# Position-bias tables stored four times in DRAM, and strips read from four copies

**Trace summary.** The page is one execution under the profiler, slowest core; times in us unless marked ns, Lnnn a source line. Parts: engine busy times, 40 slices in busy tenths (PEclk is TensorE's granted clock), DMA queues, the critical chain, the costliest instruction groups (busy, mean ns, idle before and its releaser), DMA issues.

```text
span 415.8 us, 7808 instructions; the slowest of 8 cores (408.0 to 415.8 us)
## 1 busy us (share of the span) xinstructions
PE 399.3 (96%) x3095; PEld 374.5 (90%) x3095; DVE 193.1 (46%) x497; ACT 131.9 (32%) x259; POOL 146.2 (35%) x201
## 2 busy tenths in 40 slices
PE   7999997899999999999999999999999999999993
PEld 6889996789888998997998897799999999999993
DVE  2798529757969665792333246113233332320002
ACT  4884132134353443585333305314000000020000
POOL 5942459647380877446064000043000000001220
PEclk9999999699999999999999999999999999999999
DMA  7989989999978699989999995239888988888401
GB/s 198 326 255 285 218 157 296 250 223 237 253 172 258 117 191 243 321 293 305 325 325 328 323 353 245 103 115 314 278 273 281 296 292 280 282 273 293 191 0 54
DMA packets 22171, 102.10 MB, mean 246 GB/s; under 512 B 4732, under 2 KB 7640, under 8 KB 13836
## 3 DMA queue, kind: packets, MB, share of 16 engines
q1 hardware_dynamic: 18576, 85.71, 64.5%
q0 software_dynamic: 3392, 15.85, 17.3%
q10 hardware_dynamic: 168, 0.06, 0.1%
HBM read 91.90 MB, written 14.45 MB: 256 GB/s over the span
## 4 chain that ended last, share of the span: by engine, by line
PE 79%; DMA 8%; DVE 4%; ACT 3%; POOL 3%; issue 1%; SPq 1%; DVEq 0%; ACTq 0%; POOLq 0%
PE bank L735 30%; PE bank L719 20%; PE bank L1038 10%; PE bank L881 5%; DMA strip<-o_scratch_dram 3%; PE bank L758 3%; DMA raw<-w_dram 2%; PE bank L819 2%; DMA x_all<-x_dram 2%; DVE sp L1467 2%; PE bank L800 2%; PE bank L926 1%; PE bank L835 1%; PE bank L808 1%; POOL w_lo L396 1%
## 5 line engine op out<-in xcount | busy, mean ns | idle before, releaser
L735 PEld LDWEIGHTS bank<-xn,raw 128*128 128x128 f32 x832 | 96.5, 190 | 1.0 <-issue 1.0
L735 PE MATMUL bank<-xn,raw 128*128 128x136 f32 x832 | 96.8, 279 | 0.6 <-issue 0.6
L679 POOL TENSOR_SCALAR xn<-xT,vec 128x136 f32<-128x136 f32 x24 | 18.1, 753 | 183.5 <-DVEq L1553 183.4
L719 PE MATMUL bank<-h,w_hi 128*128 128x356 f32 (+1 forms) x384 | 80.2, 326 | 0.0
L719 PEld LDWEIGHTS bank<-h,w_hi 128*128 128x128 f32 x384 | 64.9, 191 | 2.3 <-issue 2.0
L396 POOL TENSOR_TENSOR w_lo<-raw,w_hi 128x1024 fp32r<-128x1024 f32 x18 | 43.0, 2391 | 56.3 <-ACT w_hi L1054 56.3
L719 PE MATMUL bank<-h,w_lo 128*128 128x356 f32 (+1 forms) x192 | 49.0, 323 | 0.0
L1054 ACT ACTIVATE w_hi<-raw 128x1024 fp32r<-128x1024 f32 x30 | 31.5, 1054 | 45.3 <-PE bank L719 18.7
L735 PE MATMUL bank<-mixT,raw 128*128 128x136 f32 x352 | 41.6, 279 | 0.0
L735 PEld LDWEIGHTS bank<-mixT,raw 128*128 128x128 f32 x352 | 41.3, 190 | 0.1
L1038 PE MATMUL bank<-gated,raw 128*128 128x136 f32 x352 | 40.9, 279 | 0.0
(11 more groups left out here) (203 smaller groups left out, 548.7 us busy)
## 6 DMA issues: line engine op xcount, KB each, us to landing
raw<-w_dram SPq DMA_DIRECT2D x63, 1024.0 KB, 6.8
ks_T<-ks_dram POOLq DMA_DIRECT2D x5, 768.0 KB, 8.1
out_ks_dram<-ks_T SPq DMA_DIRECT2D x5, 768.0 KB, 8.9
vs<-vs_dram POOLq DMA_DIRECT2D x1, 3840.0 KB, 17.5
out_vcs_dram<-vs SPq DMA_DIRECT2D x5, 768.0 KB, 13.9
strip<-e_scratch_dram POOLq DMA_DIRECT2D x12, 256.0 KB, 8.7
x_all<-x_dram SPq DMA_DIRECT2D x8, 356.0 KB, 9.8
out_ck_dram<-ck_dram SPq DMA_DIRECT2D x3, 768.0 KB
```

Source lines behind the costliest of these rows:

```text
L679: pool.tensor_scalar(xn2[:, k, :], xT[:, k, :], vec[:, gain + k:gain + k + 1], None, ALU.mult)\
L719: last = pe.matmul(out[:, 0:cn], wt[i][:, w], rhs[:, kc, part, c0:c0 + cn], start=kc == 0 and m == 0, stop=kc == KC - 1 and m == 2)
L735: last = pe.matmul(out[:, 0:OT], w[:, kc * P:(kc + 1) * P], rhs[:, kc, 0:OT], start=kc == 0, stop=kc == KC - 1)
```

**Old kernel.**

| what | value |
|---|---|
| time, median of 3 (range) | 418.59 us (417.42 to 419.5) |
| profiled execution: time / span of its slowest core (5) | 417.71 us / 415.8 us |
| spans of cores 0 to 7 | 413.5, 409.8, 408.0, 411.1, 410.5, 415.8, 413.0, 409.3 us |
| busy, core 5: TensorE / VectorE / ScalarE / GpSimd | 96% / 46% / 32% / 35% |
| strip loads on the chain of waits, core 5 | 3% of the span |
| strip from the even table, 256 KB: median to landing | 8.7 us |
| DMA, 36 to 44 us: busy share, rate | 0.95, 294 GB/s |
| DMA, 52 to 56 us: busy share, rate | 0.63, 70 GB/s |
| granted TensorE clock, 36 to 68 us / 68 to 76 us | 1.00 / 0.81 |

**Task.**

```python
def t5_bucket(dist): ...          # distance -> one of 32 buckets
bias = rel_bias(table, dilation * jnp.maximum(sub_dist, 0))
s = jnp.einsum('gnqhd,gnkhd->gnhqk', qb, kk) * ATT_SCALE + bias
p, lse = masked_softmax_stats(s, valid)          # per branch
...                                              # branches combined by their denominators
x = x + mixer_outputs(att, u_full, ...)          # then cross attention, then SwiGLU
```

**Modification.** The scratch tensors of the even and odd tables get four copies (30,720 and 15,360 bytes apart), each table is stored four times by one DMA that repeats its source, and each strip load takes partitions 0 to 31 from the first copy, 32 to 63 from the second, and so on. The number of DMA issues, the bytes a strip reads and the order of the queue stay.

```diff
+STRIP_COPIES = 4
...
             pool.wait_ge(tab_done, 3)
-            for t, name in ((g_tab, "g_scratch"), (e_tab, "e_scratch"), (o_tab, "o_scratch")):
-                pool.dma_start(A[name], t[:, :]).then_inc(tabs_stored, 16)
+            pool.dma_start(A["g_scratch"], g_tab[:, :]).then_inc(tabs_stored, 16)
+            for t, name, length in ((e_tab, "e_scratch", E_LEN), (o_tab, "o_scratch", O_LEN)):
+                copies = bass.AP(tensor=A[name].tensor, offset=0, ap=[[length, NH], [NH * length, STRIP_COPIES], [1, length]])
+                pool.dma_start(copies, t[:, :].unsqueeze(1).broadcast_to([NH, STRIP_COPIES, length])).then_inc(tabs_stored, 16)
...
             def load_strip(head):
                 i = head % 2
                 for name, length, a, n in (("e_scratch", E_LEN, 0, E_STRIP), ("o_scratch", O_LEN, E_STRIP, O_STRIP)):
-                    pool.dma_start(strip[i][:, a:a + n], bass.AP(tensor=A[name].tensor, offset=head * length,
-                                                                 ap=[[1, P], [1, n]])).then_inc(strip_in[i], 16)
+                    rows = P // STRIP_COPIES
+                    src = bass.AP(tensor=A[name].tensor, offset=head * length,
+                                  ap=[[NH * length + rows, STRIP_COPIES], [1, rows], [1, n]])
+                    pool.dma_start(strip[i][:, a:a + n], src).then_inc(strip_in[i], 16)
...
-SCRATCH = {"g_scratch": (NH, GL), "e_scratch": (NH, E_LEN), "o_scratch": (NH, O_LEN)}
+SCRATCH = {"g_scratch": (NH, GL), "e_scratch": (STRIP_COPIES, NH, E_LEN), "o_scratch": (STRIP_COPIES, NH, O_LEN)}
```

**Forecast.** TensorE, busy 96% of the span, sets the time; waits of 2.93 + 1.40 and 1.3 us of lower clock put about 5.6 us at stake. Slowest core from 415.8 to 412 to 413, time 414.5 us, range 411.0 to 418.5.

**After the run.** Run time went up by 0.62%.

The kernel takes 420.76 us (median of 14 runs, 418.61 to 422.19), the one before 418.58 us beside it (14 runs, 417.32 to 419.5). The ratio is 1.0062, 95% interval 1.0049 to 1.0075: slower by 0.6%.

A forecast was written before the change was run, and what follows sets the result against it.

The forecast's parts named there:

- The strips get faster, by 3 to 4 us each: Strip loads of the first attention pair: bringing the other cores to core 2's early bias takes 3 to 4 us off a strip.
- the low rate of the queues: DMA queues from 52 to 56 us, little else in flight: 70 GB/s at 0.63 busy, against 294 GB/s at 0.95 earlier.
- 128 rows that read the same 2.5 KB of DRAM hold each other up: Strip loads of the first attention pair: the bet that they are slow, 13.33 us on the slowest core, from this shared read.
- The stores cost little: Fourfold table stores: they were to cost little, as GpSimd idles 13.2 us behind them.
- Core 2 shows what an early strip is worth, and the slowest core sets the time: First bias: at 51.96 us on core 2, no such wait, span 408.0; the slowest core goes from 415.8 to 412 to 413.
- The strongest way to slower: GpSimd holds VectorE as long as now, and faster strips collide with the weight loads, for 421 us: GpSimd's next split product and sample-bias copies meet VectorE's scaling, strips meet weight loads: 421 us; slower by over 0.5%: 0.10.

**Why the prediction was wrong.**

- **The strips get faster, by 3 to 4 us each.** This is the step that failed, and the main cause of the outcome: every strip load went from 16 DMA engines to 4, and the strips came later. The prediction read the low rate of the queues as the cost of 128 rows on one piece of DRAM, and took it as given that a load stays on all 16 engines. The change wrote the source as 4 groups of 32 rows, and the packets of the odd strips (240 of six rows and 48 of two, where 192 and 192 stood) show each load on 4 engines. The even strips' packets fell from 0.475 to 0.252 us, but each engine carries four times as many of a load's packets, and the first bias, which GpSimd makes from the first strips, started 12.9 us behind the issue of its strip in place of 11.7. With the same four copies read as 32 groups of 4 rows, so that 16 engines carry the load, the kernel took 418.47 us, ratio 0.9983 (0.9966 to 1.0000): the loss of 0.6% is gone. With one copy and 4 engines it took 428.1 us, ratio 1.0211.
- **128 rows that read the same 2.5 KB of DRAM hold each other up.** Borne out as a mechanism: on 16 engines four copies cut the even strips' packets from 0.475 to 0.277 us. Wrong as what bounds the first strips: with the loads on 16 engines the bias still started 11.6 us behind the issue. The low rate from 52 to 56 us (70 GB/s at a busy share of 0.63) was read as strips alone; it did not tell what they had waited for before. With the four copies on 16 engines and the load of the key mask moved some 19 us ahead, that length fell to 9.1 us and the time to 416.06 us, ratio 0.9912 (0.9885 to 0.9939).
- **The stores cost little.** Right: with the fourfold stores alone the kernel took 419.03 us, ratio 1.0003 (0.9982 to 1.0024).
- **Core 2 shows what an early strip is worth, and the slowest core sets the time.** The link from the first bias to TensorE's wait for the scaled probabilities holds in every profiled run that loads the key mask: cores that start it by 53 us have at most 0.4 us of that wait, those behind 56 us have 1.7 us or more. But the size was misread. The bias of core 2 started 4.1 us ahead of core 5's, and 1.8 us of that were an earlier issue of the strip, at 40.81 us on core 2 (the row below) and 42.65 on core 5; from issue to start the two differ by 2.3 us (11.15 and 13.40), not 3 to 4. Nor is core 2 a fast core: in 18 of 19 executions of the kernel before beside a later run its span ran from 408.1 to 417.5 us, so it is early in one execution and late in another.

```profile
40.81 0.54 POOL L582 DMA_DIRECT2D strip<-o_scratch_dram  x1
```

- **The strongest way to slower: GpSimd holds VectorE as long as now, and faster strips collide with the weight loads, for 421 us.** The time, 420.76 us, came close to it by luck. The first half came about (TensorE waited 4.40 us in this stage on the slowest core, before 4.33), the second did not: the strips were not faster. Instead GpSimd's 24 strip issues took 0.68 to 0.71 us each where they took 0.54 to 0.56, some 0.14 x 24 = 3.4 us of its time. On the slowest core a late last strip (4.71 us) also left TensorE 2.0 us without the low part of a weight (the remainder that GpSimd makes of it behind the bias), a wait of at most 0.3 us on every core of every profiled run with 16 engines a load. How the 0.6% splits between landing, issues and that wait was not measured.

**What to carry to other kernels.**

Before a DMA pattern is split into groups, look at its outermost extent: the same bytes in 32 groups of 4 ran on 16 engines, in 4 groups of 32 on 4. The counts of packets by size show it where the busy share does not, since that share fell (17.3% to 14.8%) while the loads got later. A load that lands late is to be read together with what stands ahead of it in its queue: here, with four copies, moving the key mask ahead gave what shorter packets alone did not. And a start that is early on one core is to be split into an earlier issue and a shorter load before it is taken for the load's worth.

**What the runs showed of the hardware.**

- The engines a load runs on follow the outer extent of its pattern (4 or 32), and the issue on GpSimd follows them: 0.68 to 0.71 us with 4 engines, 0.55 to 0.57 us with 16 and the same three dimensions (medians).
- With 4 engines, 3,168 to 3,176 packets of 8 or 24 bytes appear on the queue, some 132 for each of the 24 loads; with 16 engines there are at most 8. What they are stays open.
- Four copies of the table shorten the strips' packets. On 16 engines those of 4,096 B fell from 0.475 to 0.277 us and those of 4,608 B from 0.478 to 0.373 us, on 4 engines from 0.336 to 0.252 us and from 0.757 to 0.490 us. What the number of engines does to them differs by size, and stays open.
- In the run with one copy and no load of the key mask, GpSimd stood 4.7 to 9.3 us ahead of the issue of a later load, on every core, with no releaser in the profile. The kernel before was not profiled beside it, so whether the missing load brings the wait stays open.
